# Expert weight slabs as 16 KB of consecutive rows per partition, with channels and feed-forward columns renumbered

**Profiler page.** One profiled execution on the slowest core, in us unless ns is written; L12 is line 12 of the kernel. 1 busy time (PEld: TensorE's weight loads), 2 busy tenths in 40 slices (PEclk: granted clock), 3 DMA queues, 4 the chain that ended last, 5 costly groups with the idle time before them and its releaser, 6 DMA issues.

```text
span 1986.6 us, 19927 instructions
## 1 busy us (share of the span) xinstructions
PE 1447.0 (73%) x8301; PEld 866.9 (44%) x8301; DVE 593.7 (30%) x675; ACT 487.7 (25%) x636; POOL 106.7 (5%) x92
## 2 busy tenths in 40 slices
PE   4877898656556666566665556658799989879998
PEld 2865586311111111111111111117689879658987
DVE  2485655300000000000000000016555555655544
ACT  3443442200000000000000000015443444444443
POOL 1453200200000000000000000000000000000000
PEclk8978899787888878777787888878999998999999
DMA  9422577499999999999999999994344534314450
GB/s 330 151 85 87 215 250 265 187 416 417 417 417 419 419 417 417 417 418 419 418 417 417 417 419 420 417 390 154 133 170 172 198 138 170 128 64 170 170 194 40
DMA packets 138336, 565.10 MB, mean 284 GB/s; under 512 B 4704, under 2 KB 5856, under 8 KB 105520
## 3 DMA queue, kind: packets, MB, share of 16 engines
q1 hardware_dynamic: 135728, 555.80, 70.9%
q0 software_dynamic: 2080, 7.06, 1.2%
q10 hardware_dynamic: 480, 1.57, 0.2%
HBM read 563.36 MB, written 1.05 MB: 284 GB/s over the span
## 4 chain that ended last, share of the span: by engine, by line
DMA 44%; PE 43%; DVE 7%; ACT 3%; issue 2%; SPq 1%; POOL 1%; DVEq 0%; ACTq 0%; POOLq 0%
DMA ring_b<-in_w_exp_down_dram 21%; DMA ring_b<-in_w_exp_gate_dram 16%; PE PS L1763 11%; PE PS L1764 11%; PE PS L1765 11%; DMA ring_b<-in_w_exp_up_dram 3%; PE PS L2061 3%; PE PS L2075 2%; DMA ring_a<-in_w_exp_up_dram 1%; PE PS L1747 1%; DMA ring_a<-in_ada_w_dram 1%; PE PS L1892 1%; DMA ring_a<-in_w_out_dram 1%; DVE parts L1107 1%; DMA ring_a<-in_w_in_dram 1%
## 5 line engine op out<-in xcount | busy, mean ns | idle before, releaser
L2061 PE MATMUL PS<-ring_a,arena 128*32 128x512 f32 x1280 | 193.0, 732 | 121.9 <-DMA ring_a<-in_w_exp_up_dram 65.7
L2075 PE MATMUL PS<-ring_b,arena 128*32 128x512 f32 x768 | 131.1, 817 | 107.2 <-DMA ring_b<-in_w_exp_down_dram 107.2
L2061 PE MATMUL PS<-ring_b,arena 128*32 128x512 f32 x768 | 132.8, 828 | 100.2 <-DMA ring_b<-in_w_exp_up_dram 66.8
L1763 PE MATMUL PS<-hT,parts 128*128 128x256 f32 x672 | 192.8, 287 | 9.8 <-POOL hT L582 7.6
L1493 DVE TENSOR_TENSOR arena<-PS,arena 128x512 f32<-128x512 f32 x16 | 11.1, 692 | 606.6 <-PE PS L2061 606.6
L1764 PE MATMUL PS<-hT,parts 128*128 128x256 f32 x672 | 192.2, 286 | 0.0
L1765 PE MATMUL PS<-hT,parts 128*128 128x256 f32 x672 | 192.1, 286 | 0.0
L1107 DVE TENSOR_TENSOR parts<-ring_a,parts 128x2048 fp32r<-128x2048 f32 (+1 forms) x62 | 141.6, 2291 | 106.2 <-ACT parts L691 105.9
L1613 DVE TENSOR_TENSOR parts<-ring_a,parts 128x2048 fp32r<-128x2048 f32 x60 | 137.4, 2292 | 106.4 <-ACT parts L999 105.7
L2061 PEld LDWEIGHTS PS<-ring_a,arena 128*32 128x32 f32 x1280 | 37.8, 121 | 268.8 <-DMA ring_a<-in_w_exp_up_dram 110.0
L691 ACT ACTIVATE parts<-ring_a 128x2048 fp32r<-128x2048 f32 (+1 forms) x62 | 116.6, 1890 | 137.9 <-PE PS L1765 104.7
(11 more groups left out here) (280 smaller groups left out, 1726.5 us busy)
## 6 DMA issues: line engine op xcount, KB each, us to landing
ring_a<-in_w_exp_gate_dram SPq DMA_DIRECT2D x48, 2048.0 KB, 23.9
ring_b<-in_w_exp_down_dram SPq DMA_DIRECT2D x48, 2048.0 KB, 26.4
ring_b<-in_w_exp_up_dram SPq DMA_DIRECT2D x32, 2048.0 KB, 26.5
ring_a<-in_w_exp_up_dram SPq DMA_DIRECT2D x32, 2048.0 KB, 26.2
ring_b<-in_w_exp_gate_dram SPq DMA_DIRECT2D x16, 2048.0 KB, 26.6
ring_a<-in_w_exp_down_dram SPq DMA_DIRECT2D x16, 2048.0 KB, 26.7
ring_a<-in_w_up_dram SPq DMA_DIRECT2D x16, 2048.0 KB, 8.7
ring_a<-in_w_down_dram SPq DMA_DIRECT2D x16, 2048.0 KB, 7.6
```

Source lines behind the costliest of these rows:

```text
L1763: mm(out, left[0], right[0], start=start, stop=False)
L2061: ins = mm(PS[32 * j:32 * j + 32, side, :], xe[:, 2 * q + kk, :], w[:, kk, j * NB:(j + 1) * NB], start=q == 0 and kk == 0, stop=q == 3 and ...
L2075: ins = mm(PS[32 * j:32 * j + 32, 2 + n, :], hidT[:, i, 32 * j:32 * j + 32], w[:, j, n * NB:(n + 1) * NB], start=i == 0, stop=i == 3)
```

**Starting point.**

| what | value |
|---|---|
| median of three timed runs | 1990.01 us (1987.15 to 1994.46) |
| span of the profiled execution | 1986.6 us |
| PE (matmul) busy | 1447.0 us, 73% of the span |
| chain that ended last, DMA | 44% |
| chain that ended last, PE | 43% |
| bytes moved, mean rate over the span | 565.10 MB, 284 GB/s |
| gate and up loads in the loop's form, 2048 KB each | x128, median 23.9 to 26.6 us from issue to landing |
| down loads, 2048 KB each | x64, median 26.4 and 26.7 us |

**Computes.**

```python
def expert_choice_ffn(h, w_router, w_gate, w_up, w_down):
    B, S, D = h.shape
    cap = EC_CAPACITY_FACTOR * S // N_EXPERTS
    logits = jnp.einsum('bsd,de->bse', h.astype(jnp.float32), w_router.astype(jnp.float32))
    affinity = jax.nn.softmax(logits, axis=-1)
    top_w, top_idx = lax.top_k(affinity.transpose(0, 2, 1), cap)
    xe = jax.vmap(lambda hb, ib: hb[ib])(h, top_idx)
    hid = jax.nn.silu(jnp.einsum('becd,edf->becf', xe, w_gate)) * jnp.einsum('becd,edf->becf', xe, w_up)
    ye = jnp.einsum('becf,efd->becd', hid, w_down) * top_w[..., None].astype(h.dtype)
    ...
```

**Patch.** Each expert slab becomes one run of 2 MB of consecutive rows, with 16 KB of it in each partition: two neighbouring channels for gate and up, four neighbouring feed-forward rows for down. So that the operands agree, channel block `k` of the second norm, the router, the gather, the norm's gain, `scale2` and `shift2` becomes every second channel of a pair of blocks (`paired`), which adds two loads into `vpair`, two small transposes and two copies at the start, and splits the router's weight load in two; the hidden activations are turned by every fourth column, and the order of the down products follows.

```diff
         vrow = tmp[:, 0:P]
+        vpair = tmp[0:12, P:3 * P]
         ssq = sb("ssq", [P, 6, T, 2])
...
+        def paired(k):
+            return bass.ds(2 * P * (k // 2) + k % 2, P, step=2)
         def by_rows(v):
...
                 sp.dma_start(vrow[v:v + src.shape[0], :], src).then_inc(vrow_in, 16)
+            sp.dma_start(vpair[0:4, :], A["norm_ffn_w"][0].rearrange("(r c) -> r c", c=2 * P)).then_inc(vrow_in, 16)
+            sp.dma_start(vpair[4:12, :], A["ada_b"][0, 3 * D:5 * D].rearrange("(r c) -> r c", c=2 * P))\
+                .then_inc(vrow_in, 16)
             for name, _ in FIRST_SLABS:
...
-                    sp.wait_ge(vrow_in, 16 * 8)
+                    sp.wait_ge(vrow_in, 16 * 10)
                     sp.wait_ge(vrow_in2, 16 * 3)
...
                     w = A["w_exp_gate"] if i < 4 else A["w_exp_up"]
-                    return w[0, e, (i % 4) * 256:(i % 4 + 1) * 256, :].rearrange("(k p) n -> p k n", p=P), 2
-                rows = A["w_exp_down"][0, e].rearrange("(j i p) n -> i p j n", j=4, p=P)
-                return rows[i - 8], 4
+                    return w[0, e, (i % 4) * 256:(i % 4 + 1) * 256, :].rearrange("(p k) n -> p (k n)", k=2)
+                return A["w_exp_down"][0, e, (i - 8) * NB:(i - 7) * NB, :].rearrange("(p q) n -> p (q n)", q=4)
...
             for i in range(R):
-                load(AT_EXPERT + i, *expert_slab(0, i))
+                load(AT_EXPERT + i, expert_slab(0, i), dst=slot(AT_EXPERT + i))
             with sp.Fori(0, NE - 1) as e:
...
                     sp.sem_inc(slot_passed, 1)
-                    src, k = expert_slab(e + ahead // PER_EXPERT, ahead % PER_EXPERT)
-                    sp.dma_start(kn(AT_EXPERT + ahead, k), src).then_inc(slab_in[slot_of(AT_EXPERT + ahead)], 16)
+                    src = expert_slab(e + ahead // PER_EXPERT, ahead % PER_EXPERT)
+                    sp.dma_start(slot(AT_EXPERT + ahead), src).then_inc(slab_in[slot_of(AT_EXPERT + ahead)], 16)
             for i in range(R, PER_EXPERT):
-                load(AT_EXPERT + (NE - 1) * PER_EXPERT + i, *expert_slab(NE - 1, i))
+                n = AT_EXPERT + (NE - 1) * PER_EXPERT + i
+                load(n, expert_slab(NE - 1, i), dst=slot(n))
...
             link(pool.memset(wr[:, :, :], 0.0))
-            pool.dma_start(wr[:, :, 0:NE], A["w_router"][0].rearrange("(k p) e -> p k e", p=P)).then_inc(wr_in, 16)
+            for a in range(2):
+                pool.dma_start(wr.rearrange("p (q a) e -> p q a e", a=2)[:, :, a, 0:NE],
+                               A["w_router"][0].rearrange("(q p a) e -> p q a e", p=P, a=2)[:, :, a]).then_inc(wr_in, 16)
...
             link(dve.tensor_copy(vcol[:, :], bank("vecT", 0)[:, 0:P]))
+            pairs = bank("vecT", 0)[:, P:P + 24].rearrange("p (a r) -> p r a", a=2)
+            dve.tensor_copy(vcol[:, V_NF:V_NF + 8].rearrange("p (r a) -> p r a", a=2), pairs[:, 0:4])
+            link(dve.tensor_copy(vcol[:, V_AB + 24:V_AB + 40].rearrange("p (r a) -> p r a", a=2), pairs[:, 4:12]))
...
                     pe.wait_ge(xn_ready[half], 2 * n + 2)
-                    turn(job, [xn[:, t, k * P:(k + 1) * P] for k in range(4 * half, 4 * half + 4) for t in range(T)])
+                    turn(job, [xn[:, t, paired(k) if n == 1 else bass.ds(k * P, P)]
+                               for k in range(4 * half, 4 * half + 4) for t in range(T)])
...
                 for i in range(4):
-                    ins = mm(bank(job, 0)[:, i:i + 1], (part2 if s >= 6 else part[:, s % 2, :])[:, i * P:(i + 1) * P],
+                    ins = mm(bank(job, 0)[:, i:i + 1],
+                             part2[:, paired(i)] if s >= 6 else part[:, s % 2, i * P:(i + 1) * P],
                              mean32[:, 0:1],
...
             pe.wait_ge(consts_in, 16)
-            pe.wait_ge(vrow_in, 16 * 8)
+            pe.wait_ge(vrow_in, 16 * 10)
             pe.wait_ge(vrow_in2, 16 * 3)
             begin("vecT")
+            for a in range(2):
+                nc.tensor.transpose(bank("vecT", 0)[:, P + 12 * a:P + 12 * a + 12], vpair[:, bass.ds(a, P, step=2)],
+                                    consts[0:12, C_ID:C_ID + 12])
             end(nc.tensor.transpose(bank("vecT", 0)[:, 0:P], vrow[:, :], ident), "vecT")
...
-            pe.wait_ge(wr_in, 16)
+            pe.wait_ge(wr_in, 32)
             begin("rt")
...
                         for i in range(2):
-                            ins = mm(bank(job, b), xn_parts[i][:, t * D + k * P:t * D + (k + 1) * P], onehot[:, t, :],
+                            rows = xn_parts[i][:, t * D:(t + 1) * D]
+                            ins = mm(bank(job, b), rows[:, paired(k)], onehot[:, t, :],
                                      start=t == 0 and i == 0, stop=t == 1 and i == 1)
...
                 pe.wait_ge(hid_ready, e + 1)
-                for i in range(4):
-                    ins = nc.tensor.transpose(PS[:, 0, i * P:(i + 1) * P], hid[:, i * P:(i + 1) * P], ident)
+                for q in range(4):
+                    ins = nc.tensor.transpose(PS[:, 0, q * P:(q + 1) * P], hid[:, bass.ds(q, P, step=4)], ident)
                 ins.then_inc(hid_turned, 1)
...
                     for n in range(2):
-                        for j in range(4):
-                            ins = mm(PS[32 * j:32 * j + 32, 2 + n, :], hidT[:, i, 32 * j:32 * j + 32],
-                                     w[:, j, n * NB:(n + 1) * NB], start=i == 0, stop=i == 3)
+                        for q in range(4):
+                            ins = mm(PS[32 * q:32 * q + 32, 2 + n, :], hidT[:, q, 32 * i:32 * i + 32],
+                                     w[:, q, n * NB:(n + 1) * NB], start=i == 0, stop=i == 3)
                     ins.then_inc(slab_done, 1)
...
                 pe.wait_ge(ye_ready, 2 * e + 2)

```

**Estimate beforehand.** The prediction took slab transfers to bound the expert loop: 31 us off there, less 1 us for added loads and 2 us for strided reads ahead of it, gave 1962 us, range 1954 to 1984.

**Outcome.** Run time went down by 1.2%.

The changed kernel takes 1967.32 us (median of four runs, 1966.96 to 1968.31); the kernel before, timed beside it, 1989.05 us. The medians differ by 21.7 us, or 1.1%; the ratio on record is 0.9877, with a 95% interval from 0.9853 to 0.9901, so the kernel is faster by 1.0 to 1.5%. The span of the profiled execution falls from 1986.6 to 1965.8 us.

What follows compares the result with a forecast made beforehand.

Steps and rivals of the forecast that it cites:

- The expert loop is bound by transfers: Expert loop: after the first expert, slab landings set the time, 60.2 us per expert; the gain is the transfer-rate gain.
- 16 KB packets follow the line through 4 and 8 KB packets: Loop's slab loads: 12 ns per packet plus 149 ns per 4 KB; expert 58.3 us, 31 us off over 15.5 experts.
- Strided operands and the added loads: Ahead of the first expert: two small loads add 1 us, strided reads in router and gather operands 2 us.
- The sum of 28 us: Whole kernel: 31 us off in the expert loop, less 1 us and 2 us added ahead of it.
- The likeliest rival: Expert loop: packets beyond 8 KB gain nothing, only down slabs gain, 12 us, kernel 1981 us; no separate chance given.
- The strongest way to slower: Slab loads: 2 MB runs make engines collide, 413 GB/s, 61 us an expert, near 2005 us; slower by over 0.5%: 0.06.

**Why the prediction was right in its mechanism and too large in its size.**

The main cause: each DMA packet (a run of 4, 8 or 16 KB in one partition) costs the engine that carries it about 9.5 ns beyond its bytes, and the change cuts the packets of an expert from 256 to 96 for each engine. 160 x 9.5 ns = 1.5 us; over the 15.5 experts whose slabs lie on the chain (six of the 192 slabs are loaded ahead) this is 23.6 us, and the loop shrank by 23.3 us. Laying the same slabs in 8 KB rows gave an expert in 59.64 us, in 4 KB rows 61.44 us, against 58.71 us in 16 KB rows, with the same bytes and products each time.

- *The expert loop is bound by transfers, so the gain is the gain in rate.* Right. The rate rose from 418 to 429 GB/s and the loop's length fell from 944.1 to 920.9 us, nearly the same ratio (0.974 and 0.975); TensorE waits for slabs before and after.
- *16 KB packets follow the line through 4 and 8 KB packets.* Right as a line, and mis-sized as a term: this is the step that was off. The forecast took 161 ns for 4 KB and 310 ns for 8 KB out of two mixed windows of 19 and 36 us, so 12 ns per packet and 607 ns for 16 KB. Loops with rows of one length throughout give 160.0 ns (61.44 us over 384 packets), 310.6 ns and 611.6 ns. Both inputs were good to 1 ns, but the line puts 16 KB at three times the 8 KB time less twice the 4 KB time, so the errors of -0.6 and +1.0 ns made most of the -4.6 ns at 16 KB. An expert gained 1.5 us instead of 2.0, and the loop 23 us instead of 31.
- *Strided operands and the added loads cost 3 us ahead of the loop.* Not seen; both terms were estimates. The loop's first product came 0.5 us later; in the other five traces here it lies between 383.9 and 386.8 us, with and without the added parts, so that half microsecond is within what executions differ by. The gather, the 32 products that pick the experts' tokens, took 9.59 us, not more than its 10.22 before.
- *The two misses lay against each other*: 8 us too much gained, 3 us too much paid. A further 2.0 us were lost behind the loop, in code that the change doesn't touch; with 16 KB runs scattered in memory the same code took 656.8 us, as before. In 50 us of that stretch (1400 to 1450 us before, 1377 to 1427 us after) the mean granted clock was 0.86 of full speed (2.4 GHz) before and 0.77 after, so more of it ran at the lower level, 1.2 GHz; in the scattered run it was 0.83. That goes with the 2.0 us; why it differed wasn't tried. The sum of 28 us came out at 21.7 us, and the forecast of 1962 us at 1967.3; that it came so near is in part luck, since the miss of the loop's gain alone was 8 us.
- *The likeliest rival, that packets beyond 8 KB gain nothing.* Out: from 8 to 16 KB in all slabs an expert still gains 0.93 us (59.64 to 58.71 us).
- *The strongest way to slower, engines that collide in one run of memory.* Out: with the 16 KB pieces one behind the other and with the pieces 64 KB apart the loads went at 429 GB/s. A gate or up slab was one run of 2 MB in the kernel before, too; only the order of its rows in the partitions and the length of the pieces changed.

Drawn out to no packets at all, the line leaves 58.71 us less 96 x 9.5 ns, 57.8 us for twelve slabs of 2 MB (25.17 MB), or 435 GB/s; this is an estimate, since no run went beyond 429 GB/s. The Trainium skill, "DMA: Bandwidth & Descriptors", section "Where 436 GB/s comes from", puts the ceiling of the ports at 435.2 GB/s. The estimate from the loops comes out there; that the ports are what the loops would run into wasn't tested.

With 128 partitions and 2 MB in each load, every layout here ran at between 410 and 429 GB/s, so the length of the rows was worth 4.4% of the rate. The Trainium skill, "DMA: Bandwidth & Descriptors", section "Rules for kernel authors", names 128 partitions and at least 1 MiB per DMA for the maximum. All layouts here meet that and still differ, so by these runs it isn't the whole of the condition.

**What to carry to other kernels.**

Where a stage is held by transfers that keep all sixteen engines busy, lengthen the run of each partition by renumbering the contracted index, in both operands. Here that cost two small loads, two small transposes and two copies ahead of the loop, and no time that could be told from what executions differ by. Price it by packets: count those that vanish for each engine and take about 9.5 ns each, as measured here between 4 and 16 KB. In this loop going from 4 to 8 KB gave 2.9%, and from 8 to 16 KB 1.6%; by the same line the next doubling would give about half of that (an estimate, no run has longer rows). Don't extrapolate such a line from mixed windows: fit it on the period of the loop, since the error of a small difference grows with the step.

**What the runs showed of the hardware that was not expected.**

Some loads held the engine that issues them, SyncE, for several microseconds, and it cost nothing. The rows of the issuing line in the kernel before (duration of an issue in ns: least, median, most):

```profile
L525 SPq DMA_DIRECT2D ring_b<-in_w_exp_down_dram x45: 373/4900/9307, 392.2 to 1241.7; - x45
L525 SPq DMA_DIRECT2D ring_a<-in_w_exp_gate_dram x45: 1623/2229/4566, 403.3 to 1254.0; - x45
L525 SPq DMA_DIRECT2D ring_a<-in_w_exp_down_dram x15: 367/368/368, 390.5 to 1223.2; - x15
```

And of its line in the kernel after:

```profile
L532 SPq DMA_DIRECT2D ring_b<-in_w_exp_down_dram x45: 332/333/333, 392.7 to 1217.2; - x45
L532 SPq DMA_DIRECT2D ring_a<-in_w_exp_gate_dram x45: 332/333/337, 398.6 to 1231.6; - x45
```

A down slab of 512 packets was issued in 0.37 us in some places of the loop, and held SyncE for up to 9.3 us in others; with 128 packets no issue of these took over 0.34 us. The same row with all slabs in 8 KB rows, then in 4 KB rows:

```profile
L535 SPq DMA_DIRECT2D ring_b<-in_w_exp_down_dram x45: 372/373/373, 394.0 to 1231.6; - x45
...
L536 SPq DMA_DIRECT2D ring_b<-in_w_exp_down_dram x45: 373/4722/6247, 394.3 to 1259.6; - x45
```

With 4 KB rows nearly every issue held SyncE, with 8 KB rows none. Six slabs under way are 192 packets for each engine in the one case and 96 in the other, so the likely reason is a queue with room for fewer than 192, but that wasn't tested. With nearly every issue held the engines were still at 102.6%, their packets took the 164 ns that 4 KB packets took in the kernel before, and the expert took the 61.4 us that the packets account for. So a long issue can stand in a chain of waits as the mark of full engines; that the held queue causes the few microseconds by which the kernel before spreads more than the changed one wasn't tested.
